# Mixture-of-experts stage: five small moves around the heavy experts of a one-core transformer kernel

### What is the reference?

```python
sh1, sc1, g1, sh2, sc2, g2 = jnp.split(c_act @ w_mod[layer] + b_mod[layer], 6, axis=-1)
...
for e in range(N_EXPERTS):                       # 16
    a = jax.nn.silu(hf @ w_gate[e]) * (hf @ w_up[e])
    y = y + combine[:, e:e + 1] * (a @ w_down[e])
...
shift, scale = jnp.split(c_act @ w_mod + b_mod, 2, axis=-1)   # mla_shared_kv
```

### What does the change do?

It has five parts.

1. The 20 halves in `moe0` are dealt to the heavy experts as 4, 5, 5 and 6 in place of 5 each. An expert with four halves skips its first place for one; this holds for the one heavy expert of `moe1` that has four halves, too.
2. At the last expert no half stands between its last low part and `gated_lows`; what is left of its halves runs behind `gated_lows`.
3. POOL issues the first three modulation loads of `moe0` after the first, second and third piece that PE finishes from the first heavy expert's gate weights on, in place of all three when the last light expert's up product is done.
4. In `down`, PE waits for a unit's low part just ahead of that unit's first products, in place of for both units' low parts ahead of all.
5. After the last expert PE transposes (`turn`) first and then spreads the gate (`gate_rows`); before, it was the other way round.

```diff
--- before.py
+++ after.py
@@ -303,8 +303,8 @@
     p.out_a_mods = p.mods(2)
     p.moe0 = experts_plan(p, 0, 0, list(range(EXPERTS)))
     halves = [(n, h) for n in STAGES["moe0"] for h in range(2)]
-    for i, at in enumerate(range(LIGHT * PER_GROUP, EXPERTS)):
-        p.moe0.halves[at] = halves[5 * i:5 * i + 5]
+    for at, (first, last) in zip(range(LIGHT * PER_GROUP, EXPERTS), ((0, 4), (4, 9), (9, 14), (14, 20))):
+        p.moe0.halves[at] = halves[first:last]
     for at, k in zip((13, 14, 15), (3, 2, 2)):
         n = p.take("mod", k)
         p.moe0.evals[at] = range(n, n + k)
@@ -900,8 +900,10 @@
             wait_full(pool, plan.att_a.scores[7])
             load_mods(STAGES["out_a"])
             inverse_rms(plan.moe0.norm.stat)
-            wait_piece(pool, 2 * plan.moe0.up[LIGHT * PER_GROUP - 1] + 1)
-            load_mods(STAGES["moe0"])
+            for i, (n, h) in enumerate((n, h) for n in STAGES["moe0"] for h in range(2)):
+                if i < SLOTS_OF["moe0"]:
+                    wait_piece(pool, 2 * plan.moe0.gate[LIGHT * PER_GROUP] + i)
+                load_mod(n, h)
             inverse_rms(plan.latents.stat)
             wait_full(pool, plan.kv_mods[-1][1])
             pool.wait_ge(updated, TB * plan.latents.after)
@@ -1330,8 +1332,6 @@
 
                 def down(at):
                     units = m.units[at]
-                    for v, _ in units:
-                        wait_emptied(pe, m.unit_use[v])
                     if m.starts[at]:
                         wait_halves(pe, m.needs[at])
                     for h in range(2):
@@ -1340,6 +1340,8 @@
                         first, end = m.starts[at] and h == 0, m.ends[at] and h == 1
                         wait_high(s)
                         for v, w in units:
+                            if h == 0:
+                                wait_emptied(pe, m.unit_use[v])
                             for n in range(2):
                                 y, ns = y_half(w)[:, n * 512:(n + 1) * 512], slice(n * 512, (n + 1) * 512)
                                 for k in range(2):
@@ -1408,8 +1410,8 @@
                 pe.wait_ge(act_ready, m.acts + UNITS)
                 pe.wait_ge(mods_taken, eval_base(m) + evals)
                 last_units = m.units[EXPERTS - 1]
+                turn(last_units)
                 gate_rows([unit_gate(m, v) for v, _ in last_units], MOD[m.nth] + G2).then_inc(gate_filled, 1)
-                turn(last_units)
                 down(EXPERTS - 1)
                 pe.wait_ge(gate_taken, m.nth + 1)
                 wait_taken(pe, m, LIGHT - 1)
@@ -2437,7 +2439,8 @@
                         gated_lows(earlier)
                     feed(g + 5)
                     if heavy:
-                        one_half()
+                        if len(halves) > 4:
+                            one_half()
                         feed(2 * m.down[at - 1] + 4)
                         one_half()
                         feed(2 * m.down[at - 1] + 5)
@@ -2457,11 +2460,14 @@
                         feed(u + 4)
                     products(at)
                     feed(u + 5)
-                    one_half()
+                    if at < EXPERTS - 1:
+                        one_half()
                     if at and not heavy:
                         feed(2 * m.down[at - 1] + 5)
                         y_lows(at - 1)
                 gated_lows(m.units[EXPERTS - 1])
+                while halves:
+                    one_half()
                 feed(2 * m.down[-1] + 4)
                 y_lows(EXPERTS - 1)
                 for b, use in enumerate(m.scatter):
```

### What did one profiled run look like?

The page is one execution under the profiler, slowest core; times in us unless marked ns, Lnnn a source line. Parts: engine busy times, 40 slices in busy tenths (PEclk is TensorE's granted clock), DMA queues, the critical chain, the costliest instruction groups (busy, mean ns, idle before and its releaser), DMA issues.

```text
span 2706.1 us, 32875 instructions
## 1 busy us (share of the span) xinstructions
PE 2487.4 (92%) x13426; PEld 2129.2 (79%) x13426; DVE 1673.4 (62%) x1486; ACT 1317.7 (49%) x1794; POOL 92.0 (3%) x121
## 2 busy tenths in 40 slices
PE   4988999898888999998999999799997999999999
PEld 3867777787777777777878997689975899887898
DVE  6757888785757777775544555655556555644554
ACT  3544776343545766643444444544445444444443
POOL 1000000010000000000000000000001000000000
PEclk9997999998997999999999999999999999999999
DMA  8713999993624988873535584335542455563553
GB/s 279 247 60 135 339 346 331 338 313 108 237 79 138 324 289 293 303 259 120 192 124 174 183 268 140 125 124 188 188 160 87 140 190 186 162 201 125 171 187 125
DMA packets 231301, 539.89 MB, mean 200 GB/s; under 512 B 21072, under 2 KB 29808, under 8 KB 231152
## 3 DMA queue, kind: packets, MB, share of 16 engines
q1 hardware_dynamic: 208992, 471.82, 50.9%
q0 software_dynamic: 15520, 59.77, 6.2%
q10 hardware_dynamic: 6640, 6.20, 1.2%
HBM read 533.54 MB, written 4.19 MB: 199 GB/s over the span
## 4 chain that ended last, share of the span: by engine, by line
PE 64%; DVE 16%; DMA 8%; ACT 7%; issue 4%; POOL 1%; SPq 1%; ACTq 0%; DVEq 0%
DVE w_low L2067 7%; PE pair L958 6%; PE pair L960 6%; PE Y L1074 6%; PE pair L966 6%; PE Y L1076 6%; PE Y L1084 5%; PE pair L991 4%; PE pair L992 4%; PE pair L997 4%; DMA raw<-in_exp_w_down 4%; ACT w_high L1639 3%; DMA raw<-in_exp_w_gate 2%; PE Y L1346 2%; PE Y L1348 2%
## 5 line engine op out<-in xcount | busy, mean ns | idle before, releaser
L2067 DVE TENSOR_TENSOR w_low<-raw,w_high 128x2048 fp32r<-128x2048 f32 (+3 forms) x456 | 1022.0, 2247 | 624.3 <-ACT w_high L1639 619.7
L1639 ACT ACTIVATE w_high<-raw 128x1024 fp32r<-128x1024 f32 (+3 forms) x912 | 911.0, 1038 | 794.8 <-PE Y L1084 203.4
L958 PE MATMUL pair<-hT_high,w_high 128*128 128x256 f32 x1280 | 315.2, 286 | 14.3 <-DVE hT_low L2123 14.3
L960 PE MATMUL pair<-hT_low,w_high 128*128 128x256 f32 x1280 | 314.6, 285 | 0.0
L958 PEld LDWEIGHTS pair<-hT_high,w_high 128*128 128x128 f32 x1280 | 248.8, 194 | 17.1 <-DVE hT_low L2123 15.8
L991 PE MATMUL pair<-w_high,hT_high 128*128 128x512 f32 (+1 forms) x612 | 241.2, 395 | 14.0 <-DVE hT_low L2123 8.7
L960 PEld LDWEIGHTS pair<-hT_low,w_high 128*128 128x128 f32 x1280 | 248.9, 194 | 0.9
L992 PE MATMUL pair<-w_high,hT_low 128*128 128x512 f32 (+1 forms) x612 | 240.1, 393 | 0.0
L1076 PE MATMUL Y<-w_high,gated_low 128*128 128x512 f32 x528 | 205.8, 390 | 0.0
L1074 PE MATMUL Y<-w_high,gated_high 128*128 128x512 f32 x528 | 205.7, 390 | 0.0
L1346 PE MATMUL Y<-w_high,gated_high 128*128 128x512 f32 x320 | 133.6, 418 | 39.6 <-DVE gated_low L2383 35.0
(11 more groups left out here) (364 smaller groups left out, 3688.1 us busy)
## 6 DMA issues: line engine op xcount, KB each, us to landing
raw<-in_exp_w_gate SPq DMA_DIRECT2D x128, 512.0 KB, 4.7
raw<-in_exp_w_up SPq DMA_DIRECT2D x128, 512.0 KB, 5.1
raw<-in_exp_w_down SPq DMA_DIRECT2D x128, 512.0 KB, 4.9
raw<-in_w_up SPq DMA_DIRECT2D x128, 512.0 KB, 4.7
raw<-in_w_down SPq DMA_DIRECT2D x128, 512.0 KB, 4.4
work<-in_w_mod POOLq DMA_DIRECT2D x48, 1024.0 KB, 7.7
raw<-in_ret_w_in SPq DMA_DIRECT2D x96, 512.0 KB, 4.7
raw<-in_ret_w_out SPq DMA_DIRECT2D x32, 512.0 KB, 4.0
```

The source lines that it names most:

```text
L958: nc.tensor.matmul(ps[:, f, :], high[:, k, f * P:(f + 1) * P], hT_high[:, kk, :], start=(kk == 0 and f % 2 == 0), stop=False)
L960: nc.tensor.matmul(ps[:, f, :], high[:, k, f * P:(f + 1) * P], hT_low[:, kk, :], start=False, stop=False)
L1639: nc.scalar.activation(w_high[:, s % HIGH, part], raw[:, s % RAW, part], ACT.Copy).then_inc(high_ready, 1)
L2067: V.tensor_tensor(w_low[:, s % HIGH, 0:n], part, w_high[:, s % HIGH, 0:n].bitcast(F32), ALU.subtract).then_inc(low_ready, 1)
```

### What were the times without the change?

| | us |
|---|---|
| time, median of 3 runs | 2724.21 (2710.43 to 2724.91) |
| time of the profiled execution | 2707.92 |
| its span | 2706.1 |
| PE busy | 2487.4 (92%) |
| DVE busy | 1673.4 (62%) |
| ACT busy | 1317.7 (49%) |
| chain that ended last, by engine | PE 64%, DVE 16%, DMA 8%, ACT 7% |
| one half piece of `in_exp_w_down` (512 KB), issue to landing, median | 4.9 |

### What was predicted before the run?

PE bounds the kernel where the change acts, except in two holes. 7.6 + 3 + 2 + 1 - 0.5, about 13 us, gives 2711 from 2724 or 2695 from the profiled run; predicted 2708 us, range 2694 to 2720.

### What happened to the run time?

Run time stayed within half a per cent, down by 0.34%.

| | before | after |
|---|---|---|
| time, median of 20 runs each (us) | 2719.09 (2706.54 to 2726.16) | 2706.93 (2698.66 to 2722.35) |
| ratio after to before | | 0.9966, 95% interval 0.9952 to 0.9981 |
| time of the profiled execution (its span) | 2707.92 (2706.1) | 2708.04 (2706.2) |
| first gate product of the first heavy expert to the end of the last heavy down product | 169.71 | 156.35 |

By the ratio the kernel became 0.34% faster, about 9.2 us of 2719, with an interval of 5 to 13 us (the two medians lie 12.2 us apart). The two profiled executions are equally long, and yet the stretch on which the change acts is 13.36 us shorter in the second. So the stretch is read, not the span.

The account below looks back on a forecast made before the run.

Parts of the forecast that it names:

- the first hole: At the first heavy expert, three loads together delay a down piece; spreading them gains 5.3 us plus 2.3 of slow clock, 7.6.
- one half less at the first heavy expert: Some 3 us less for DVE behind the first idle stretch lets it keep up, so most of the gain is kept.
- new waits of some 2 us: Behind the first idle stretch, where DVE works without a gap; expected to be paid for by the half that left.
- The half off the path at the last expert: Moving a 3.11 us half behind the last low parts gains about 3 us, bounded by the gate's 1.95 us there.
- The clock of the last down product: At the last expert, if the clock stays up, 2.7 us more come from the slow 6.00 us; 2 counted.
- the second hole: At the last expert, PE has 1.31 us of work in 7.00 us, then 6.00 us at clock 0.54.
- Waiting unit by unit: PE's waits for low parts in the down products: under 1 us at a few places, 1 in the sum.
- The late modulation: Fewer halves at the first heavy expert delay the third modulation, used by the second, costing about 0.5 us.
- The slower end that was named: Later loads collide with next up and gate pieces, another 5 us hole: some 2736 us; slower by over 0.5% chance 0.06.
- The second expert layer: In `moe1`, the moves were to nearly cancel; no term in the sum.

### Why was the prediction right, and where it missed?

**The main cause.** The kernel gained because two idle stretches of TensorE (PE) in the heavy experts of the first expert layer closed or shrank, and with them the time that PE lost to the slow clock behind them. PE's waits there fell from 14.4 to 5.5 us; most of the rest of the gain is the clock. From the first heavy gate product to the end of the last heavy down product the profiles have 169.71 us before and 156.35 after, 13.36 less. Of that 7.87 come from the first hole (24.82 to 16.95 us up to the end of the down product behind it), 4.45 from the last expert (35.26 to 30.81 us from the third heavy down product's end on), 1.04 from between. These are readings of one profile each; the kernel's time shows the gain of the whole change, but is too coarse to show that of any one part.

**The first hole was the loads, as predicted.** The step said that three modulation loads issued together hold up a down piece of the weights, worth 7.6 us with the slow clock; the profiles show 7.87. With the loads issued together again, and all else of the change in place, a down piece was 13.31 us under way, that part of the stretch was back at 25.12 us and the whole at 166.22: 9.9 of the 13.4 us were gone. Of these 8.2 lie up to the end of that down product and are the loads'; 1.6 are a fall of the clock further on, which other profiles show as well.

**The loads alone were not the whole gain.** With them apart and nothing else changed the stretch took 164.59 us in one profile and 168.92 in another, whose weights came late from the start; the kernel's time (ratios 0.9987 and 0.9995) shows no gain that could be told from none. VectorE (DVE) binds behind the hole: in the first of these profiles it was busy 27.66 of 28.30 us there, and 2.4 us were given back. The prediction had it that one half less at the first heavy expert lets it keep up. That is right in direction, but the half of 3 us was worth less: with five halves for each heavy expert, in the otherwise changed kernel, the next down product begins 2.2 us later and the stretch is 1.5 us longer. The new waits of some 2 us that were expected there are 2.3 (0.3 at the transposes, 2.0 at the down product), but they are not new: before, 2.8 us stood in the same places.

**The half off the path at the last expert: over-sized.** One half of a modulation, 3.11 us of VectorE's time, was moved from ahead of the last low parts to behind them. This term was given as about 3 us; the profiles show 1.89 (21.53 to 19.64 us up to the last down product). The prediction saw that the gate's products now stand between the transposes and the down product, and priced them at the full clock: the first unit's low part was done at 618.73, but the down product began only behind them, at 620.35. With the gate's products back ahead of the transposes the down product began 1.54 us sooner, 3.43 sooner than before, which is the half's 3.11 and a little more. But there its first 3.40 us ran at a clock of 0.51 and it took 1.54 us longer, so the whole was the same. In the change itself the clock falls a little earlier, over the transposes and the gate's products, which took 1.94 and 2.57 us in place of 1.31 and 1.95: these 1.25 us are what is missing from the half's 3.11. The slow clock there is no chance of this profile: it came in all four profiles with the transposes first, with 4.4 to 4.8 us for the two together in place of 3.26.

**The clock of the last down product.** The step had the clock stay up across the second hole and counted 2 us for it; the last down product got 2.56 us shorter (13.73 to 11.17 us). But the clock did not stay up: it fell ahead of that product, and with the 1.25 us above the clock gave 1.3 us net.

**Waiting unit by unit: under-sized.** PE now waits for the low part of one window of tokens (a unit) just ahead of that unit's products. This was put at under 1 us at a few places, 1 in the sum. With the wait for both units put back the stretch was 3.6 us longer: 1.1 us of waits, the rest mostly one more fall of the clock (one down product took 12.74 in place of 11.13 us). How much of that fall is the wait's doing and how much chance, one profile does not tell. Nor does the kernel's time show this part or the fourth half less: with either put back its ratio to before was 0.9954 and 0.9953, not above the whole change's 0.9966.

**The late modulation.** Fewer halves at the first heavy expert make the third modulation, which the second one uses, late: it cost a wait of 0.3 us, 0.5 were counted. The slower end that was named, later loads that collide with the next weights, did appear once, with the loads apart alone: while the modulation loads held about half of the transfers (50.4% of the 16 DMA engines), a gate piece was 14.09 us under way, and PE waited 4.07 us; it took that kernel back to where it had been, not to the 12 us above the time before that were named without a working.

**The second expert layer.** It was to come out nearly even. In its last two heavy experts PE's waits are 4.0 us after the change and 3.1 before: a wait of 2.0 us is new at the down product of the expert with four halves (0 in the three profiles without that change, 2.0 to 2.7 in the five with it), and the last expert's wait for `gated_low` shrank from 3.1 to 1.2 us. From the layer's first gate product to its last update of the residual it took 388.7 us after and 382.9 before; over all profiles 384.2 to 389.8 with the change there and 382.9 to 386.1 without. So a loss of a few us is neither shown nor excluded.

**The sum and the time.** 13 us were forecast, the stretch gave 13.36, the kernel 9.2 by the ratio, with an interval that ends at 13. By parts the stretch gave 7.87 us at the first hole against 7.6 forecast, 4.45 at the last expert against 5, and 1.04 between against 0.5. The forecast of 2708 us was near the measured 2706.93 with some luck: it started from a median of 2724 of three runs, and 20 runs put the time before at 2719. Whether 4 us are lost again elsewhere stays open. In the profiled pair the spans are alike, though the profiled execution before was 11 us faster than its kernel's median. The first heavy gate product starts 3.5 us later after the change (475.17 in place of 471.72). The first update of the residual behind the first expert layer then starts at 640.2 us in place of 650.1, the last one behind the second expert layer at 1239.8 in place of 1241.4. These are the lines of that update (its first and last start stand in them) before the change, after it, and in the two profiles with the loads apart alone:

```profile
L2471 DVE TENSOR_TENSOR x<-x,work x4: 1224/1224/1225, 650.1 to 1241.4; 128x1024 f32<-128x1024 f32 x4
```

```profile
L2477 DVE TENSOR_TENSOR x<-x,work x4: 1224/1224/1226, 640.2 to 1239.8; 128x1024 f32<-128x1024 f32 x4
```

```profile
L2473 DVE TENSOR_TENSOR x<-x,work x4: 1224/1225/1225, 654.0 to 1254.8; 128x1024 f32<-128x1024 f32 x4
```

```profile
L2473 DVE TENSOR_TENSOR x<-x,work x4: 1224/1224/1224, 641.8 to 1238.2; 128x1024 f32<-128x1024 f32 x4
```

From the first to the last it is 599.6 us after, and 600.8 and 596.4 in the two others, whose code there is that of before, against 591.3 before. The same code thus spreads over 9.5 us in three profiles, and the 8.3 us that the pair loses there are within that. But in the four other profiles whose code there is changed it is 598.8 to 606.8 us. With them the changed code takes 601.8 us on average and the code of before 596.2: the two ranges overlap, so a loss of some 5 us there, which would explain the missing 4, is not shown and not excluded.

### What carries over to other kernels?

Bulk loads that are needed later should not be issued at the moment when a new phase first needs its weights; tie each to a piece that the consumer has finished, and look whether the next engine in line, here VectorE, can use the time. When an idle stretch is priced, add the slow clock behind it, and ask what is put into the place that becomes free. Where a change acts on 6% of a kernel whose runs differ by 0.7%, compare the stretch between two fixed products across several profiles, not the spans of two.

### What did the runs show of the hardware?

- At the last expert the clock fell in all eight profiles; where it fell differed. After a wait of 2.90 us it slowed the transposes and the gate by 1.25 us; after two waits of 1.03 and 1.30 us it slowed the down product by 1.54 us; after one of 5.0 us it slowed that product by 1.3 to 2.6 us (12.49 and 13.73 against 11.17).
- The clock also fell where TensorE had no wait by it. With the loads apart alone (second profile) the matmuls stood 0.43 us apart, in place of 0.23, from 528.38 to 531.36 us, with the engine at work since 513.70. Just ahead of that stood 24 products of one column each (524.70 to 527.43 us). The same 24 stand there in all eight profiles; behind them the clock fell in three, in which the next 72 products took 18.05 to 18.20 us, against 16.58 to 16.61 in the other five.
- The same code got different slow stretches: the last down product, behind a wait of 5.0 us in each of three profiles, took 13.73, 13.73 and 12.49 us. The Trainium skill, page "TensorE: Matmul & The Clock Gate", Part 1 on the clock gate, says that the number of slow matmuls varies from run to run of one kernel; these three agree.
